# First attention: the first map's scale moves from the probabilities into the matrix that turns them

## The chip, the cores and the metric

The kernel runs on one core of one Trainium2 chip. The metric is the device time of one execution in microseconds (us). Three runs of the kernel before gave 2675.77, 2674.84 and 2675.65 us, a median of 2675.65.

The engines are named as in the profile: PE is TensorE (PEld its weight loads), DVE is VectorE, ACT is ScalarE, POOL is GpSimd, SP the engine that issues the weight DMAs.

## The reference

Two transformer blocks on 512 tokens of width 1024. The part that is changed is the first block's attention, which subtracts a second softmax map from a first:

```python
s = jnp.einsum('bqhpd,bkhpd->bphqk', qi, k).astype(jnp.float32) * scale + bias   # p = 0, 1: two maps
p = jax.nn.softmax(s, axis=-1)
w = p[:, 0] - lam * p[:, 1]
return jnp.einsum('bhqk,bkhd->bqhd', w.astype(v.dtype), v)
```

There are 8 heads, 512 queries and 512 keys, two maps a head, 32 wide for queries and keys, 64 wide for values. `lam` is one number, computed from four small vectors. `bias` falls with the distance between query and key, with a slope of the head's own. After the attention come a norm for each head, a pool branch, a short convolution, an output projection and a feed-forward; the second block follows with three more attentions and a layer of retrieved experts.

## The kernel before

The kernel is written engine by engine: each engine has its own program, and semaphores order them. Nothing is scheduled by a planner; what stands in a program's loop is the order on that engine.

The first attention, `attention("diff")`, runs over 32 units: 8 heads by 4 blocks of 128 queries. A unit passes through the engines like this (u is the unit's number):

- PE, `scores(u)` (L718 to L721): six products of a part of the queries with the keys, three for each map, into two PSUM banks.
- DVE, `logits(u)` (L1594): for each map one custom instruction that adds the distance bias and keeps the smallest value of each row.
- ACT (L1149): two exponentials. The first map's goes to `S[2 + u % 2]` in SBUF, the second map's to a PSUM bank. Each also gives its row sum, in a column of the small tile `small`.
- DVE, `normalise(u)` (L1599 to L1617): the reciprocals of both sums (L1611); the second map times its reciprocal and minus lambda (L1615, PSUM to PSUM); the first map times its reciprocal, plus that (L1616, into `S[4 + u % 2]`, which raises `p_ready`).
- PE, `turns(u)` (L736): four transposes of 128 x 128 against the identity, into the PSUM bank that the second map stood in.
- ACT (L1161): a copy of the turned map to SBUF.
- PE, `values(u)` (L747): the product with the values, four fp32 products of 128 rows. ACT copies a head's result out after its fourth unit (L1168).

In each round of its loop, PE does `scores(u)`, then `keep_busy(u)`, then `turns(u - 2)`, then `values(u - 3)`. `keep_busy` (L783) makes `BUSY` products of 512 columns into a PSUM bank that nobody reads. DVE does `logits(u)`, then `normalise(u - 1)`. ACT does the two exponentials of u, the copy of u - 1, and in every second round a `modulation` (L1180).

The modulation is other work that the stage carries along. Sixteen slabs of the matrix `w_ada` come by DMA into two places of `raw`. POOL multiplies a whole slab, 128 x 2048 numbers, with the row of the condition (`pool.tensor_tensor(w, w, c_rows, ALU.mult)`, L488; both inputs and the output lie in SBUF), ACT sums it up (L1180), and then SP may load the next slab but one into that place. POOL has nothing else to do in this stage. Before and after the stage it splits weight slabs into two parts (L462, L467).

The names: `arena` and `tab` are tiles in SBUF (`S[...]` are pieces of `arena`, the identity is a piece of `tab`), `small` is a SBUF tile of single columns, `banks` is PSUM.

Of the kernel before, what the change touches and what calls it, by code (L numbers as in the profile page):

```python
# [6 lines left out]
P = 128  # L7
# [6 lines left out]
FFN_GROUPS = (8, 8, 6)  # L14
HEADS = 8
HD = 64
BUSY = 3
STAGE_FILL = 3
HEAD_BUSY = 4
MEM = 256  # L20
# [42 lines left out]
ALU = mybir.AluOpType  # L63
# [39 lines left out]
def build(nc, x_in, stream, cols_in, tables_in, mem_in, keys_in, u_rows, v_rows, out):  # L103
# [3 lines left out]
    with ExitStack() as ctx:  # L107
# [32 lines left out]
        small = sb("small", [P, 88])  # L140
# [5 lines left out]
        bank = [two_banks[i // 2][:, 512 * (i % 2):512 * (i % 2) + 512] for i in range(8)]  # L146

        def at(start, *shape):
            size = 1
            for n in shape:  # L150
                size *= n
            v = arena[:, start:start + size]
            if len(shape) == 2:
                v = v.rearrange("p (a b) -> p a b", b=shape[1])
            if len(shape) == 3:
                v = v.rearrange("p (a b c) -> p a b c", b=shape[1], c=shape[2])
            return v

        ident, mean_all, mean_64, mean_128 = (tab[:, i * P:(i + 1) * P] for i in range(4))
# [6 lines left out]
        S = [at(512 * i, 512) for i in range(8)]  # L166
# [80 lines left out]
        act_step, dve_step = sem("act_step"), sem("dve_step")  # L247
# [90 lines left out]
        L_SLOTS = {_kind: [S[0], S[1]] for _kind in BRANCHES}  # L338
        L_SLOTS["diff"] = [S[0], S[1], at(12288, 512), at(12800, 512)]
        recip_counts = at(512 * 6, 1024)  # L340

        def ada_rows(slab):

# [191 lines left out]
        def _(pe):  # L535
# [3 lines left out]
            mm = pe.matmul  # L539
# [160 lines left out]
            def attention(kind):  # L700
# [30 lines left out]
                def turns(u):  # L731
                    h, q = us[u]
                    take(p_ready)
                    b = turn()
                    for j in range(a["k1"](q) - a["k0"](q)):
                        last = pe.transpose(bank[6 + b][:, P * j:P * j + P], S[4 + u % 2][:, P * j:P * j + P], ident)  # L736
                    last.then_inc(turn_ready[b], 1)

# [65 lines left out]
            for g in range(2):  # L804
                b = work()
                for r in range(2):
                    last = mm(bank[4 + b][64 * r:64 * r + 64, :], c_("w_pool", 64 * g, 64)[64 * r:64 * r + 64, :],
                              S[g][64 * r:64 * r + 64, :], start=True, stop=True, skip_group_check=True)
# [5 lines left out]
            b = work()  # L814
            for i in range(4):
                take(square_ready)
                for q in range(QT):
                    last = mm(head_root(b, i)[:, P * q:P * q + P], S[i][:, P * q:P * q + P], mean_64,
                              start=q == 0, stop=True, skip_group_check=True)
# [34 lines left out]
            for br in BRANCHES:  # L854
                features_on_partitions("A", 1)
                if br == "fox":
                    b = lin()
# [6 lines left out]
                elif br == "swa":  # L864
# [3 lines left out]
                    b = lin()  # L868
# [18 lines left out]
                for m in range(4):  # L887
                    b = lin()
                    last = product(bank[b][:, :], [(w_tile(slot, 512 * k + P * m), act_tile("B", k))
                                                   for k in range(4)])  # L890
# [36 lines left out]
            for h in range(HEADS):  # L927
# [5 lines left out]
                for q in range(QT):  # L933
                    b = work()
                    for half in range(2):
                        last = mm(bank[4 + b][:, KEYS * half:KEYS * half + KEYS],
                                  peer_q[:, h % 2, half, P * q:P * q + P], keys[:, 2 * h + half, :],
                                  start=True, stop=True)
# [6 lines left out]
            for k in range(KD):  # L945
# [3 lines left out]
                last = mm(to, lo, ident_r[:, :], start=False, stop=True, skip_group_check=True)  # L949
            last.then_inc(rows_ready, 1)  # L950
            for q in range(QT - 1):
                b = turn()
                for i in range(3):
                    last = pe.transpose(bank[6 + b][:, P * i:P * i + P], picks[:, q, i, :], ident)
# [29 lines left out]
            for q in (QT - 1, *range(QT - 1)):  # L984
                for m in range(KD):
                    last = mm(two_banks[q][:, P * m:P * m + P], X[:, m, P * q:P * q + P], ident, start=m % 4 == 0, stop=False,
                              skip_group_check=True)
# [474 lines left out]
        def _(dve):  # L1462
            take = Taken(dve).take
            at_ = {"tile": 0, "work": 0, "turn": 0, "exp": 0, "normed": 0}
            own = [0]

            def step(ins):

                own[0] += 1
                ins.then_inc(dve_step, 1)  # L1470
                dve.wait_ge(dve_step, own[0])
# [88 lines left out]
            def attention(kind):  # L1560
                a = att(kind)
                us = units(a)
                n0, e0 = at_["turn"], at_["exp"]
                i = 0

                def logits(u):
                    nonlocal i
                    h, q = us[u]
                    w = P * (a["k1"](q) - a["k0"](q))
                    if q == 0 and kind == "fox":  # L1570
                        b, n = work()
                        dve.tensor_copy(ck[:, h % 2, :], bank[4 + b][:, :]).then_inc(work_free[b], 1)
                        dve.wait_ge(work_free[b], n)
                    if q == 0 and kind == "swa":
                        step(dve.scalar_tensor_tensor(out=swa_bias[:, h % 2, :], in0=swa_nd, scalar=2.0 ** -(h + 1),
                                                      in1=swa_mask, op0=ALU.mult, op1=ALU.add))
                    for p in range(a["parts"]):
                        places = len(L_SLOTS[kind])
                        L = L_SLOTS[kind][i % places][:, 0:w]
                        top = small[:, 24 + i % places:25 + i % places]  # L1580
                        b, n = work()
                        s = bank[4 + b][:, 0:w]
                        if i >= places:
                            dve.wait_ge(exp_ready, e0 + i + 1 - places)
                        first, times = 3.0e38, -1.0
                        if kind == "diff":
                            bias, times = dist[:, 384 - P * q:384 - P * q + T], 2.0 ** -(h + 1)
                        elif kind == "fox":
                            bias, times = ck[:, h % 2, 0:w], 1.0
                        elif kind == "swa":  # L1590
                            bias, first = swa_bias[:, h % 2, 256 - w:256], small[:, 48 + h:49 + h]
                        else:
                            bias = zero[:, :].to_broadcast([P, w])
                        dve.tensor_tensor_reduce(L, bias, s, times, first, ALU.add, ALU.min, top)\  # L1594
                            .then_inc(work_free[b], 1)
                        i += 1

                def normalise(u):
                    h, q = us[u]  # L1599
                    w = P * (a["k1"](q) - a["k0"](q))  # L1600
                    parts = a["parts"]
                    j = parts * u
                    dve.wait_ge(exp_ready, e0 + j + parts)
                    if u >= 2:
                        n = n0 + u - 2
                        dve.wait_ge(turn_ready[n % 2], n // 2 + 1)
                    sums = small[:, 28 + j % 4:28 + j % 4 + parts]
                    inv = small[:, 36 + 2 * (u % 2):36 + 2 * (u % 2) + parts]
                    if kind == "swa":
                        step(dve.tensor_tensor(sums, sums, small[:, 32 + j % 4:33 + j % 4], ALU.add))  # L1610
                    step(dve.reciprocal(inv, sums))  # L1611
                    p0 = p_place(kind, u, 0, n0)
                    if kind == "diff":
                        p1 = p_place(kind, u, 1, n0)
                        step(dve.tensor_scalar(p1, p1, inv[:, 1:2], small[:, 6:7], ALU.mult, ALU.mult))  # L1615
                        dve.scalar_tensor_tensor(out=S[4 + u % 2], in0=p0, scalar=inv[:, 0:1], in1=p1,  # L1616
                                                 op0=ALU.mult, op1=ALU.add).then_inc(p_ready, 1)  # L1617
                    else:
                        dve.tensor_scalar(S[4 + u % 2][:, 0:w], p0[:, 0:w], inv, None, ALU.mult).then_inc(p_ready, 1)

                for u in range(len(us) + 1):
                    if u < len(us):
                        logits(u)
                    if u >= 1:
                        normalise(u - 1)
                at_["turn"] += len(us)
                at_["exp"] += len(us) * a["parts"]
                skip(a["heads"] if kind == "diff" else a["heads"] + KD)
# [75 lines left out]
            for i in range(2):  # L1704
# [4 lines left out]
                                              op0=ALU.mult, op1=ALU.add))  # L1709
                step(dve.scalar_tensor_tensor(out=y, in0=conv_in[:, i, 2:2 + T], scalar=w[2], in1=y,  # L1710
                                              op0=ALU.mult, op1=ALU.add))
# [5 lines left out]
            for g in range(2):  # L1717
                u = pool_in[:, g, :]
                a, b = pool_sum[:, 0, :], pool_sum[:, 1, :]
# [10 lines left out]
            for g in range(2):  # L1730
                b, n = work()
# [21 lines left out]
            for i in range(5):  # L1753
                if i < 4:
# [3 lines left out]
                                             op0=ALU.mult, op1=ALU.mult).then_inc(whole_ready, 1)  # L1758
# [51 lines left out]
            for br in BRANCHES:  # L1810
                skip(4)
                if br == "fox":
# [4 lines left out]
                                             op0=ALU.mult, op1=ALU.min).then_inc(small_ready, 1)  # L1817
# [59 lines left out]
            for h in range(HEADS):  # L1877
                skip(2)
                for q in range(QT):
                    b, n = work()  # L1880
# [272 lines left out]
```

## Time and profile before

| what | value |
|---|---|
| median of three runs | 2675.65 us |
| the profiled execution | 2679.13 us |
| its span | 2677.3 us |
| mean granted clock of TensorE | 0.979 of full speed |
| PE busy | 2559.4 us, 96% of the span |
| POOL busy | 1788.6 us, 67% |
| DVE busy | 1514.0 us, 57% |
| ACT busy | 704.5 us, 26% |

The shares are means over a program of many stages. The first attention is the stretch from about 160 to 287 us, some 5% of the span. What happens in it has to be read from that stretch alone.

### The profile page before, as it was taken

What the parts mean: (1) busy time and instruction counts of PE and PEld (TensorE: products, weight loads), DVE (VectorE), ACT (ScalarE), POOL (GpSimd) and SP (SyncE); (2) the same over time, 40 slices, a digit from 0 to 9 for tenths busy, and PEclk for the clock granted to TensorE, in tenths of its full rate; (3) what the DMA queues carried; (4) which work ended last, traced back from release to release, by engine and by line L of the source; (5) the groups of instructions that cost most, each with busy time, mean ns of one, the idle gap of its engine ahead of it and who ended that gap; (6) DMA issues with size and microseconds to landing.
All of it is one profiled execution on the core that took longest, in us unless ns stands there. A gap on an engine that the chain in (4) does not pass through costs nothing.

```text
span 2677.3 us, 35908 instructions
## 1 busy us (share of the span) xinstructions
PE 2559.4 (96%) x12920; PEld 2151.3 (80%) x12920; DVE 1514.0 (57%) x3240; ACT 704.5 (26%) x1265; POOL 1788.6 (67%) x1315
## 2 busy tenths in 40 slices
PE   6999999999899999999989998999999999999999
PEld 5776778888776676677778898999999878888887
DVE  4557431121453335453558898787788276666665
ACT  2158320000232333423210011111112123333332
POOL 4836666676652252474656577999997678888885
PEclk9989999999998999999999998999999999999999
DMA  6223322222211011131223346899987899999995
GB/s 265 95 87 142 111 79 102 96 101 94 96 63 48 32 67 48 48 111 65 82 97 118 119 162 229 314 347 364 361 337 262 318 341 346 351 349 351 349 349 214
DMA packets 134764, 502.65 MB, mean 188 GB/s; under 512 B 11248, under 2 KB 53872, under 8 KB 103152
## 3 DMA queue, kind: packets, MB, share of 16 engines
q1 hardware_dynamic: 70832, 311.97, 31.9%
q0 software_dynamic: 36864, 134.23, 13.3%
q10 hardware_dynamic: 26944, 54.85, 5.4%
q8 instruction: 71, 1.16, 0.2%
q14 instruction: 53, 0.43, 0.0%
HBM read 448.58 MB, written 52.43 MB: 187 GB/s over the span
## 4 chain that ended last, share of the span: by engine, by line
PE 63%; POOL 10%; DVE 10%; DMA 8%; issue 5%; ACT 2%; ACTq 1%; SPq 0%; DVEq 0%; POOLq 0%
PE banks L589 9%; PE banks L590 9%; PE banks L591 9%; DMA raw<-weights 4%; POOL W_lo L524 4%; PE banks L914 3%; PE banks L916 3%; PE banks L915 3%; PE banks L747 3%; POOL W_lo L442 2%; PE banks L765 2%; PE banks L974 2%; PE banks L723 2%; POOL arena L498 2%; PE banks L766 2%
## 5 line engine op out<-in xcount | busy, mean ns | idle before, releaser
L467 POOL TENSOR_TENSOR W_lo<-raw,W_hi 128x512 fp32r<-128x512 f32 x376 | 494.3, 1325 | 0.0
L470 POOL TENSOR_TENSOR beat<-zero 128x1 f32<-128x1 f32 x94 | 19.8, 211 | 567.9 <-PE banks L767 218.7
L914 PE MATMUL banks<-A_hi,W_hi 128*128 128x384 f32 x1024 | 381.5, 373 | 1.4 <-issue 1.2
L916 PE MATMUL banks<-A_hi,W_lo 128*128 128x384 f32 x1024 | 347.2, 339 | 0.0
L915 PE MATMUL banks<-A_lo,W_hi 128*128 128x384 f32 x1024 | 345.8, 338 | 0.0
L442 POOL TENSOR_TENSOR W_lo<-raw,W_hi 128x2048 fp32r<-128x2048 f32 x65 | 299.5, 4607 | 5.2
L589 PE MATMUL banks<-A_hi,W_hi 128*128 128x512 f32 x680 | 268.6, 395 | 4.9 <-issue 4.9
L591 PE MATMUL banks<-A_hi,W_lo 128*128 128x512 f32 x680 | 265.4, 390 | 0.0
L590 PE MATMUL banks<-A_lo,W_hi 128*128 128x512 f32 x680 | 265.3, 390 | 0.0
L462 POOL CAST W_hi<-raw 128x512 fp32r<-128x512 f32 x376 | 249.4, 678 | 0.0
L1987 DVE TENSOR_TENSOR A_lo<-arena,A_hi 128x768 fp32r<-128x768 f32 x64 | 139.5, 2180 | 163.6 <-ACT A_hi L1442 163.4
L498 POOL DMA_INDIRECT arena<-v_rows,arena x128 | 147.8, 1154 | 75.2 <-DVE banks L1996 52.9
L914 PEld LDWEIGHTS banks<-A_hi,W_hi 128*128 128x128 f32 x1024 | 195.1, 191 | 2.1 <-issue 2.1
L915 PEld LDWEIGHTS banks<-A_lo,W_hi 128*128 128x128 f32 x1024 | 195.1, 191 | 0.0
L916 PEld LDWEIGHTS banks<-A_hi,W_lo 128*128 128x128 f32 x1024 | 193.5, 189 | 0.0
L450 POOL CAST W_hi<-raw 128x2048 fp32r<-128x2048 f32 x65 | 123.6, 1902 | 91.2 <-PE banks L916 71.6
L1996 DVE SCALAR_TENSOR_TENSOR banks<-arena,banks 128x1024 f32<-128x1024 f32 x128 | 164.3, 1284 | 6.8
L999 PE MATMUL banks<-B_hi,A_hi 128*128 128x512 f32 x384 | 152.4, 397 | 7.0 <-DVE A_lo L1987 6.7
L524 POOL TENSOR_TENSOR B_lo<-raw,B_hi 128x2048 fp32r<-128x2048 f32 x32 | 147.6, 4615 | 14.2 <-ACT B_hi L1435 13.9
L1411 ACT ACTIVATE arena<-banks 128x512 f32<-128x512 f32 x96 | 57.4, 598 | 377.4 <-PE banks L974 377.4
L589 PEld LDWEIGHTS banks<-A_hi,W_hi 128*128 128x128 f32 x680 | 128.1, 188 | 33.9 <-issue 7.7
L999 PE MATMUL banks<-W_hi,A_hi 128*128 128x512 f32 x384 | 150.7, 393 | 3.9 <-DVE A_lo L1987 3.9
(307 smaller groups left out, 6160.7 us busy)
## 6 DMA issues: line engine op xcount, KB each, us to landing
raw<-weights SPq DMA_DIRECT2D x237, 1024.0 KB, 4.8
gelu_dram<-B_plain ACTq DMA_DIRECT2D x64, 384.0 KB, 7.1
gates_dram<-arena ACTq DMA_DIRECT2D x48, 512.0 KB, 9.8
arena<-gelu_dram SPq DMA_DIRECT2D x32, 768.0 KB, 8.5
arena<-gates_dram SPq DMA_DIRECT2D x32, 768.0 KB, 11.3
arena<-weights SPq DMA_DIRECT2D x4, 1024.0 KB, 14.4
X<-x_t SPq DMA_DIRECT2D x1, 2048.0 KB, 12.2
B_plain<-weights SPq DMA_DIRECT2D x2, 1024.0 KB, 18.6
```

Source lines behind the costliest of these rows:

```text
L442: pool.tensor_tensor(W_lo[:, s % 2, :], raw[:, s % 2, :], W_hi[:, s % 2, :].bitcast(F32), ALU.subtract)\
L462: pool.tensor_copy(W_hi[:, j, cols], raw[:, j, cols]).then_inc(slab_half, 1)
L467: return pool.tensor_tensor(W_lo[:, j, cols], raw[:, j, cols], W_hi[:, j, cols].bitcast(F32), ALU.subtract)
L498: pool.indirect_dma_start(got[k % n_got], None, rows, bass.IndirectOffsetOnAxis(ap=index[:, k:k + 1].bitcast(U32), axis=0))\
L524: pool.tensor_tensor(v_lo[p % 4], raw[:, s % 2, :], v_hi[p % 4].bitcast(F32), ALU.subtract)\
L589: mm(to, lh, rh, start=i == 0, stop=False)
L590: mm(to, lh, rl, start=False, stop=False)
L591: last = mm(to, ll, rh, start=False, stop=i == n - 1)
L914: mm(to, lh, rh, start=k == 0, stop=False)
L915: mm(to, lh, rl, start=False, stop=False)
L916: last = mm(to, ll, rh, start=False, stop=k == KD - 1)
L999: mm(to, lh, rh, start=False, stop=False, skip_group_check=True)
```

## The change

`BUSY` goes from 3 to 2. In the first attention, DVE no longer scales both maps. It forms a column `ratio`, the second map's reciprocal times minus lambda times the first map's sum, and adds the second map times `ratio` to the unscaled first map. The first map's reciprocal goes into a new 128 x 128 tile `turner`, the identity times that column, and PE's turn is now a plain fp32 matrix product with `turner` in place of a transpose against the identity. `turner` has two places in `arena`. The other attentions share the code of `normalise`, and their instructions stay as they were.

```diff
-BUSY = 3
+BUSY = 2
...
+        turner = at(13312, 2, P)
...
                     for j in range(a["k1"](q) - a["k0"](q)):
+                        if kind == "diff":
+                            last = mm(bank[6 + b][:, P * j:P * j + P], S[4 + u % 2][:, P * j:P * j + P], turner[:, u % 2, :],
+                                      start=j == 0, stop=True, skip_group_check=True)
+                            continue
                         last = pe.transpose(bank[6 + b][:, P * j:P * j + P], S[4 + u % 2][:, P * j:P * j + P], ident)
...
-                    step(dve.reciprocal(inv, sums))
+                    own[0] += 1
+                    dve.reciprocal(inv, sums).then_inc(dve_step, 1)
                     p0 = p_place(kind, u, 0, n0)
                     if kind == "diff":
                         p1 = p_place(kind, u, 1, n0)
-                        step(dve.tensor_scalar(p1, p1, inv[:, 1:2], small[:, 6:7], ALU.mult, ALU.mult))
-                        dve.scalar_tensor_tensor(out=S[4 + u % 2], in0=p0, scalar=inv[:, 0:1], in1=p1,
+                        ratio = small[:, 41 + u % 2:42 + u % 2]
+                        dve.wait_ge(dve_step, own[0])
+                        step(dve.scalar_tensor_tensor(out=ratio, in0=inv[:, 1:2], scalar=small[:, 6:7], in1=sums[:, 0:1],
+                                                      op0=ALU.mult, op1=ALU.mult))
+                        dve.tensor_scalar(turner[:, u % 2, :], ident, inv[:, 0:1], None, ALU.mult)
+                        dve.scalar_tensor_tensor(out=S[4 + u % 2], in0=p1, scalar=ratio, in1=p0,
                                                  op0=ALU.mult, op1=ALU.add).then_inc(p_ready, 1)
```

On DVE, one unit of the first attention in the kernel before, from a unit's logits to the instruction that raises `p_ready`:

```order
L1594 ISA arena,small<-arena,banks 128x512
L1594 ISA small 128x1
L1594 ISA arena,small<-arena,banks 128x512
L1594 ISA small 128x1
L1611 RECIPROCAL small<-small 128x2
L1615 TENSOR_SCALAR banks<-banks,small 128x512
L1616 SCALAR_TENSOR_TENSOR arena<-arena,small,banks 128x512
```

The same place in the changed kernel:

```order
L1599 ISA arena,small<-arena,banks 128x512
L1599 ISA small 128x1
L1599 ISA arena,small<-arena,banks 128x512
L1599 ISA small 128x1
L1617 RECIPROCAL small<-small 128x2
L1623 SCALAR_TENSOR_TENSOR small<-small 128x1
L1625 TENSOR_SCALAR arena<-tab,small 128x128
L1626 SCALAR_TENSOR_TENSOR arena<-banks,small,arena 128x512
```

One instruction over 512 columns from PSUM to PSUM is gone; `ratio` (L1623) and `turner` (L1625) are new, and these two have all their inputs and their outputs in SBUF.

On PE, one round of the loop in the kernel before, from the scores to the values:

```order
L591 MATMUL banks<-A_hi,B_lo 128x512
L783 MATMUL banks<-A_hi 128x512 x3
L736 MATMUL banks<-tab,arena 128x128 x4
L747 MATMUL banks<-arena 64x128 x4
L589 MATMUL banks<-A_hi,B_hi 128x512
```

The same round in the changed kernel:

```order
L592 MATMUL banks<-A_hi,B_lo 128x512
L788 MATMUL banks<-A_hi 128x512 x2
L738 MATMUL banks<-arena 128x128 x4
L752 MATMUL banks<-arena 64x128 x4
L590 MATMUL banks<-A_hi,B_hi 128x512
```

The order is the same; there is one unread product fewer, and the four turns (L738) read `turner` in `arena` in place of the identity in `tab`.

## Rows read from the trace of the kernel before

**Rows 1.** Chain that ended last, first attention: start us, us, what.

```profile
187.43 2.18 ACT raw L1180 x4
...
217.65 2.18 ACT raw L1180 x4
...
221.47 0.83 DVE banks L1615
...
223.13 0.66 PE banks L736 x4
...
225.70 0.89 PE banks L783 x3
...
228.94 0.90 PE banks L783 x3
229.84 0.61 PE banks L736 x4
...
246.48 2.18 ACT raw L1180 x4
...
275.31 2.18 ACT raw L1180 x4
```

**Rows 2.** Groups, 165.5 to 285.5 us: busy, mean ns | idle before, releasers.

```profile
L488 POOL TENSOR_TENSOR raw<-raw,arena 128x2048 f32<-128x2048 f32 x16 | 73.2, 4578 | 70.4 <-DMA raw<-weights 40.9 <-ACT arena L1187 29.5
...
L747 PE MATMUL banks<-arena 128*64 128x128 f32 x248 | 35.5, 289 | 0.0
...
L736 PE MATMUL banks<-tab,arena 128*128 128x128 f32 x128 | 21.0, 289 | 8.1 <-DVE arena L1616 8.1
```

**Rows 3.** Timeline, one normalise: start us, us, engine, line [idle before].

```profile
205.54 0.17 DVE L1611 RECIPROCAL small<-small 128x2 f32<-128x2 f32 x1 [1.87 <-ACT banks L1149]
...
205.74 0.82 DVE L1615 TENSOR_SCALAR banks<-banks,small 128x512 f32<-128x512 f32 x1
...
206.59 0.75 DVE L1616 SCALAR_TENSOR_TENSOR arena<-arena,small,banks 128x512 f32<-128x512 f32 x1
...
207.40 0.88 PE L736 MATMUL banks<-tab,arena 128*128 128x128 f32 x4 [1.11 <-DVE arena L1616]
```

**Rows 4.** Timeline, PE after the attention: plain fp32 products, then two 512-column products.

```profile
288.26 3.81 PE L818 MATMUL banks<-tab,arena 128*128 128x128 f32 x32 [1.52 <-ACT arena L1233]
...
292.14 0.39 PE L626 MATMUL banks<-B_lo,W_hi 128*128 128x512 f32 x1
...
292.37 0.40 PE L627 MATMUL banks<-B_hi,W_lo 128*128 128x512 f32 x1
```

**Rows 5.** Timeline, a small DVE instruction beside a POOL cast, at two places.

```profile
36.42 1.17 POOL L462 CAST W_hi<-raw 128x512 fp32r<-128x512 f32 x2
36.49 0.16 DVE L1678 SCALAR_TENSOR_TENSOR gs<-mod,banks 128x8 f32<-128x8 f32 x1
...
284.95 0.61 POOL L462 CAST W_hi<-raw 128x512 fp32r<-128x512 f32 x1
285.09 0.49 DVE L1668 SCALAR_TENSOR_TENSOR gs<-mod,col 128x8 f32<-128x8 f32 x1
```

**Rows 6.** Instructions of a line: ns min/median/max, first and last start, forms.

```profile
L1610 DVE TENSOR_TENSOR small<-small x32: 152/156/927, 1020.4 to 1111.8; 128x1 f32<-128x1 f32 x32
...
L1663 DVE CAST ident_r<-tab x1: 216/216/216, 14.9 to 14.9; 128x128 fp32r<-128x128 f32 x1
```

**Rows 7.** Timeline, a DVE instruction beside a POOL instruction of 2048 columns.

```profile
1550.67 4.95 POOL L442 TENSOR_TENSOR W_lo<-raw,W_hi 128x2048 fp32r<-128x2048 f32 x1
...
1551.45 4.45 DVE L1908 TENSOR_SCALAR arena<-arena 128x512 uint32<-128x512 uint32 x1
```

**Rows 8.** Timeline, the first two products of POOL and the first unit.

```profile
165.14 9.08 POOL L488 TENSOR_TENSOR raw<-raw,arena 128x2048 f32<-128x2048 f32 x2 [29.48 <-ACT arena L1187]
...
168.13 0.82 DVE L1615 TENSOR_SCALAR banks<-banks,small 128x512 f32<-128x512 f32 x1
```

**Rows 9.** Windows of 2 us: busy (instructions) of PE, PEld, DVE, ACT, POOL; PEclk, DMA.

```profile
208.00:210.00 2.00, 2.00 (x10) 1.57 (x8) 1.93 (x5) 1.68 (x4) 1.00 (x1) 0.50 0.12 49
```

More of the change, by code:

```diff
@@ L1614, in normalise @@
                         p1 = p_place(kind, u, 1, n0)
-                        step(dve.tensor_scalar(p1, p1, inv[:, 1:2], small[:, 6:7], ALU.mult, ALU.mult))
-                        dve.scalar_tensor_tensor(out=S[4 + u % 2], in0=p0, scalar=inv[:, 0:1], in1=p1,
+                        ratio = small[:, 41 + u % 2:42 + u % 2]
[4 more added lines that the diff above has]
+                        dve.scalar_tensor_tensor(out=S[4 + u % 2], in0=p1, scalar=ratio, in1=p0,
                                                  op0=ALU.mult, op1=ALU.add).then_inc(p_ready, 1)
                     else:
+                        dve.wait_ge(dve_step, own[0])
                         dve.tensor_scalar(S[4 + u % 2][:, 0:w], p0[:, 0:w], inv, None, ALU.mult).then_inc(p_ready, 1)
```

## The prediction

> **What bounds the kernel now.** I read the chain that ended last first, then the groups of the first attention, then its timeline. The change touches that stage alone, and what follows waits for its end, so the question is how long the 32 units take.
>
> The chain shows a pattern that repeats [rows 1]: from one mark of the modulation to the mark eight units later are 246.48 - 217.65 = 28.83 us, and 28.83 us again, so 3.60 us a unit, or 7.21 us for two units and one slab of modulation. The reader is to see that no single engine holds the chain. In four units (14.4 us) it goes through ACT's exponentials, one normalise on DVE (L1615 and its successor), two turns on PE (0.66 and 0.61 us), and two groups of unread products (0.90 us). DVE's chain from exponential to turn and PE's own round take turns.
>
> POOL does not stand in that chain. The groups show what it does [rows 2]: 16 products of a slab, 4.578 us each, 73.2 us of the 120, with pauses for the next slab's DMA of 40.9 us over 14 of them, so 2.9 us between two. That is one product for every two units. POOL has slack, and its product matters here only for what it holds while it runs.
>
> **The change part by part.** The sum is made against the profiled execution, 2679.13 us, which stands 3.48 us over the median of the three runs, 2675.65.
>
> *DVE's arithmetic.* Before, from the reciprocal's start to the end of L1616 are 206.59 + 0.75 - 205.54 = 1.80 us [rows 3]. After: reciprocal 0.20 (start to next start), `ratio` 0.20 (an instruction of that form on a few columns takes 0.16 [rows 5], and its result is waited for, like the reciprocal's), `turner` 0.22 (128 x 128 from SBUF to SBUF, 216 ns [rows 6]), the last one 0.75 as before: 1.37 us. That gives back 0.43 us a unit, if nothing stops the two new instructions.
>
> *What stops them.* `ratio` has two tensor inputs in SBUF. The trace has that very form beside a POOL instruction [rows 5]: L1678 on 8 columns, with one input in PSUM, starts in the middle of a POOL cast and takes 0.16 us. L1668, also 8 columns, with both inputs in SBUF, starts at 285.09, and takes until 285.58, which is when POOL's cast ends (284.95 + 0.61 = 285.56). On one column L1610, two inputs in SBUF too, takes 156 ns in the median of 32 runs, and 927 at most [rows 6]. `turner` has one tensor input, but reads SBUF and writes SBUF. L1908 is of that form [rows 7]: it takes 4.45 us and ends at 1555.90, just after POOL's instruction of 2048 columns (1550.67 + 4.95 = 1555.62). So both new instructions wait until a running POOL instruction is over, and the one that runs in this stage is 4.58 us long. The old ones did not wait: L1615 and L1616 have an operand in PSUM, and at 168.13, in the middle of a product, L1615 took its 0.82 us [rows 8].
>
> The Trainium skill states the rule in its page "SBUF — State Buffer", section "Who interferes with whom": a VectorE instruction with two SBUF inputs, or one in a two-port mode such as `tensor_scalar` can enter, shares a port pair with GpSimd, and whichever issues first keeps the pair for its whole instruction while the other is blocked. This speaks against the change, and rows 5 to 7 agree.
>
> *Price of the stops.* DVE works in order, so a stopped normalise also holds the next unit's logits, and with them PE's next scores; ACT's exponentials and copy wait in turn, and the turn of the stopped unit. A product catches one normalise as a rule: the gap behind it is 2.9 us, and 7.21 - 4.58 = 2.63 us are free in two units, in which a second normalise finds room for itself but two do not. A normalise that comes at no special time in the product waits half of it on average, 2.29 us. DVE gives back 2 x 0.43 = 0.86 us over the two units.
>
> *PE.* A turn by transposes is one instruction for each 128 x 128 piece: 128 in 32 units. The plain fp32 values are eight in the trace where the code writes four: 248 in 31 units [rows 2]. So the new turn is eight instructions. Plain fp32 products of that shape follow each other at 3.81 / 32 = 0.12 us [rows 4], so four more are +0.48 us a turn. The unread product that goes gives back one step of 512 columns, 292.37 - 292.14 = 0.23 us [rows 4]. Of the two units of one product, PE rests in the stop before one turn, which covers the other's round; on the path stands the stopped unit: +0.48 - 0.23 = +0.25 us.
>
> *Steady state.* 2.29 - 0.86 + 0.25 = +1.68 us a product, for the 14 products behind the first two: +23.5 us.
>
> *The start.* The first two products run back to back, 165.14 to 174.22, and unit 0 is ready for `ratio` at 168.13 [rows 8]. `ratio` waits for the end of the first (169.72), `turner` then for the end of the second. The unit is done at 174.22 + 0.22 + 0.75 = 175.2; before it was at 168.13 + 1.60 = 169.7 (from L1615's start to the end of L1616, 207.34 - 205.74 [rows 3]). +5.5 us.
>
> Sum: 23.5 + 5.5 = +29.0 us. 2679.13 + 29.0 = 2708.1 on the profile's clock, 2675.65 + 29.0 = 2704.7 us as median.
>
> *Bounds.* No row shows two engines in this rhythm, so the mean wait is the open size. At the low end the stops fall early in no product, and what DVE gives back covers them: only the start's +5.5 is left, 2681. At the high end each product stops a normalise at its very beginning, 4.58 - 0.86 + 0.25 = 3.97 us, 55.6 + 5.5 = +61, 2737. I take the middle, since the rows show no reason why a unit should be ready at either end. PE's clock adds a little in between: a rest of 1.11 us before L736 [rows 3] was followed by a stretch at 0.50 of the granted clock, the lower of its two levels, 1.2 GHz [rows 9], and the eight units around it took 217.65 - 187.43 = 30.22 us in place of 28.83: 1.4 us each time, which I don't add.
>
> **The rivals.**
>
> *The lock does not reach so small instructions here.* For it: the old instructions ran 32 times beside the same products unhindered, and half of L1610's runs or more were short [rows 6]. Against it: L1668, of the same form on 8 columns [rows 5]. Then the chain decides: in four units DVE's -0.43, two turns +0.96, two groups of unread products -0.46, +0.07 in all, eight times: +0.6 us, 2676.2.
>
> *Faster.* The units fall into the 2.6 us between products, and the new turn stays at four instructions: its place is PE between p_ready and ACT's copy, and it decides when L738 counts 128 and not 256. Then each four units save 0.43 + 0.46 = 0.89 us, eight times: -7.1 us, 2668.5. For it: DVE's path to the turn is in the chain once in four units, and shorter. Against it: 248 instructions for the values [rows 2], and a free stretch too short for two units.
>
> *PE at half clock.* Rests of 2 us and more before half the turns let the granted clock fall to 0.50, as in [rows 9], for half of the stage. A round of PE takes 228.94 - 225.70 = 3.24 us at full clock [rows 1]; 6.5 at half, and 0.5 more with the longer turn at that clock: +3.4 us on 16 units, 54 us over the stops' 29, 2759. For it: the rest that was enough was short. Against it: the eight units behind that place are back at 28.83 us [rows 1], so the clock came back soon.
>
> **How the numbers follow.** About 0.2% (5 us) is what a measurement of this kernel tells from no change. Forecast, stops by POOL's products: 0.80, with the bounds 2681 to 2737 as its range. No lock: 0.08. Faster: 0.04. Half clock: 0.08. The range leaves out the three rivals, 0.20. Slower by over 0.2%: 0.80 + 0.08 = 0.88; within: 0.08; faster: 0.04.
>
> **What would show it.** In the changed kernel's trace, of `ratio` (L1623) about half the 32 should take 0.16 us and the rest up to 4.6, each ending with a product of POOL; of `turner` (L1625) a few the same, the first above all. L738 should count 256. The stage, from 160 us on, should end some 29 us after 287; DVE should show some 2.29 x 14 + 6 = 38 us of such waiting, and PE rests before L738. The products of POOL themselves should stay at 4.58 us, with longer pauses between. It is wrong if no `ratio` is longer than 0.3 us, if the units keep 3.60 us, or if time moves in any stage other than the first attention.

## The result, and the profile after

| | before | after |
|---|---|---|
| median | 2675.71 us (6 runs) | 2707.52 us (6 runs, 2696.03 to 2710.42) |
| the profiled execution | 2679.13 us | 2708.11 us |
| its span | 2677.3 us | 2706.3 us |
| mean granted clock | 0.979 | 0.973 |
| start of the heads' norm product, behind the first attention | 288.26 us [rows 4] | 322.58 us |

The ratio after to before is 1.0109, 95% interval 1.0097 to 1.0121: slower by 31.8 us. The prediction was 2704.7 us, range 2681 to 2737.

The first attention starts at the same place in both (the first logits at 162.40 and 162.48 us). It ends 34.3 us later. The row that says so is the one that answers to L818 in [rows 4], in the timeline of PE of the changed kernel:

```profile
322.58 3.81 PE L823 MATMUL banks<-tab,arena 128*128 128x128 f32 x32 [1.52 <-ACT arena L1238]
```

From there to the end of the span are 2383.7 us after and 2389.0 before. I ascribe these 5 us to no part of the change. In the profiled executions of the runs below, none of which touches anything behind this point, the same stretch took 2378 to 2386 us; the kernel before without POOL's product had 2382.1, and with two unread products 2381.0.

Now the new instructions. All instructions of their lines in the changed kernel: ns min/median/max, first and last start.

```profile
L1623 DVE SCALAR_TENSOR_TENSOR small<-small x32: 218/220/4510, 168.2 to 314.9; 128x1 f32<-128x1 f32 x32
...
L1625 DVE TENSOR_SCALAR arena<-tab,small x32: 285/286/4635, 169.8 to 315.9; 128x128 f32<-128x128 f32 x32
```

The reader is to see the distance between median and maximum. `ratio` works on a single column and takes 0.22 us, but once it took 4.51. Summed over the trace, 13 of 32 `ratio` are longer than their minimum by more than 0.05 us, by 24.4 us together, and 3 of 32 `turner`, by 8.9 us. The timeline of the changed kernel shows what they waited for: two products of POOL (L489) with the instruction of DVE that each stopped, and PE's next turn (L738).

```profile
211.85 4.54 POOL L489 TENSOR_TENSOR raw<-raw,arena 128x2048 f32<-128x2048 f32 x1 [2.27 <-DMA raw<-weights]
211.90 4.51 DVE L1623 SCALAR_TENSOR_TENSOR small<-small 128x1 f32<-128x1 f32 x1
...
217.44 1.57 PE L738 MATMUL banks<-arena 128*128 128x128 f32 x8 [3.08 <-DVE arena L1626]
...
231.22 4.63 DVE L1625 TENSOR_SCALAR arena<-tab,small 128x128 f32<-128x128 f32 x1
231.23 4.54 POOL L489 TENSOR_TENSOR raw<-raw,arena 128x2048 f32<-128x2048 f32 x1 [5.84 <-DMA raw<-weights]
```

211.85 + 4.54 = 216.39, and `ratio` ends at 216.41. 231.23 + 4.54 = 235.77, and `turner` ends at 235.85. POOL's product keeps its length; DVE stands. PE rests 3.08 us before the turn that follows, and that turn, in which the granted clock falls to 0.50 (at 218.03), takes 1.57 us.

Now the chain of waits of the changed kernel at the first unit, start us, us, what, cut to the long pieces:

```profile
168.17 1.59 DVE small L1623
...
170.02 4.17 issue
174.19 0.75 DVE arena L1626
```

From 168.17 on DVE stands in it until POOL's first two products are over (165.18 to 174.19). The 4.17 us called "issue" is most of `turner`'s stop (169.79 to 174.27): here the stop shows in the chain as waiting for nothing that the profile knows. The groups of the stage, 165.5 to 320.5 us (busy, mean ns, then idle before and releasers), answer to [rows 2]:

```profile
L489 POOL TENSOR_TENSOR raw<-raw,arena 128x2048 f32<-128x2048 f32 x16 | 72.9, 4557 | 100.7 <-DMA raw<-weights 71.2 <-ACT arena L1192 29.5
L738 PE MATMUL banks<-arena 128*128 128x128 f32 x256 | 42.5, 319 | 22.3 <-DVE arena L1626 22.3
```

L738 counts 256. PE's idle time before the turn grew from 8.1 to 22.3 us, and POOL's pauses for its slab's DMA from 40.9 to 71.2 us over 14, so 5.1 us each: the products are as long as before and further apart.

One thing went differently from what I had counted. The window of 220 to 250 us of the changed kernel (busy and instructions of PE, PEld, DVE, ACT, POOL; then the granted clock, DMA share, GB/s):

```profile
220.00:250.00 30.00, 26.85 (x153) 20.21 (x153) 21.11 (x48) 19.03 (x44) 13.65 (x3) 0.81 0.25 80
```

The granted clock is 0.81 where the kernel before had 1.00. Over the whole stage the clock stood at its lower level, 1.2 GHz, for 52.1 us; before for 18.0. Behind the start there are five falls, 30.7 us, and each came during a rest of PE of 1.6 to 3.1 us ahead of a turn, or within 0.6 us behind it.

### The profile page after: what moved, and what is told of

Its sections match the earlier page's. It is cut to its first block, busy times and chain, and to the rows that moved or that the text cites. A ratio compares the mean times of both kernels' runs of the same rounds, so it can differ in the third digit from the quotient of the medians.

```text
span 2706.3 us, 36126 instructions
## 1 busy us (share of the span) xinstructions
PE 2580.0 (95%) x13013; PEld 2172.4 (80%) x13013; DVE 1535.3 (57%) x3272; ACT 705.1 (26%) x1265; POOL 1788.4 (66%) x1315
## 4 chain that ended last, share of the span: by engine, by line
PE 55%; POOL 14%; DVE 11%; DMA 9%; issue 6%; ACT 2%; ACTq 0%; SPq 0%; DVEq 0%; POOLq 0%
PE banks L590 9%; PE banks L592 9%; PE banks L591 9%; POOL B_lo L525 4%; DMA raw<-weights 4%; POOL W_lo L443 4%; PE banks L752 3%; PE banks L770 2%; POOL arena L499 2%; PE banks L724 2%; PE banks L919 2%; PE banks L920 2%; PE banks L921 2%; POOL W_hi L451 2%; PE banks L771 2%
## 6 DMA issues: line engine op xcount, KB each, us to landing
B_plain<-weights SPq DMA_DIRECT2D x2, 1024.0 KB, 18.4
```

## The experiments

The theory (P): POOL's product holds up `ratio` and `turner`, and the change costs what these waits cost. The rivals: the longer plain turn costs it (T), or the granted clock, fallen because an unread product is missing, does (C). All medians with their interval are in the table; "stage" is the time from the first logits to the heads' norm product, "half clock" the part of it at 1.2 GHz, "waits" the time of `ratio` and `turner` over their shortest, all three from the one profiled execution, which can stand some us off the median: e5's (2688.05 us) is the fastest of its four, e11's (2673.75) the second slowest of its five.

| kernel | median us | ratio to before, 95% | stage | half clock | waits |
|---|---|---|---|---|---|
| before | 2675.71 | | 125.9 | 18.0 | |
| after | 2707.52 | 1.0109 (1.0097 to 1.0121) | 160.1 | 52.1 | 24.4 + 8.9 |
| e1 product in four pieces | 2680.68 | 1.0019 (1.0009 to 1.0030) | 135.1 | 16.3 | 8.5 + 11.8 |
| e2 product of one column | 2672.51 | 0.9990 (0.9980 to 1.0000) | 128.0 | 15.1 | 0 |
| e3 the same in the kernel before | 2675.85 | 1.0006 (0.9996 to 1.0015) | 126.0 | 18.0 | |
| e4 three unread products | 2708.48 | 1.0135 (1.0117 to 1.0153) | 159.1 | 48.6 | 24.5 + 4.5 |
| e5 `ratio` in another form | 2697.15 | 1.0086 (1.0070 to 1.0103) | 144.3 | 24.9 | 0 + 26.0 |
| e6 both in another form | 2676.51 | 0.9998 (0.9988 to 1.0008) | 129.9 | 16.4 | 0 |
| e7 kernel before, two unread products | 2680.64 | 1.0020 (1.0009 to 1.0030) | 134.9 | 45.0 | |
| e8 changed kernel, transposes | 2710.77 | 1.0129 (1.0112 to 1.0146) | 161.7 | 79.4 | 28.0 + 17.0 |
| e9 e6 with one unread product | 2678.64 | 1.0005 (0.9994 to 1.0015) | 135.2 | 35.1 | 0 |
| e10 e6 with none | 2687.06 | 1.0032 (1.0017 to 1.0048) | 135.6 | 43.0 | 0 |
| e11 e6 with transposes | 2668.18 | 0.9969 (0.9951 to 0.9987) | 126.0 | 29.9 | 0 |
| e12 no `turner`, three unread products | 2669.60 | 0.9973 (0.9964 to 0.9982) | 118.7 | 12.5 | 0 |

Every ratio is against the kernel before on the same chip, whose median was 2675.3 to 2677.9 us.

### e1: POOL's product in four pieces

```diff
-                pool.tensor_tensor(w, w, c_rows, ALU.mult).then_inc(ada_times_c, 1)
+                for piece in range(4):
+                    m, a = piece // 2, 512 * (piece % 2)
+                    pool.tensor_tensor(w[:, m, a:a + 512], w[:, m, a:a + 512], c_row[:, a:a + 512], ALU.mult)\
+                        .then_inc(ada_times_c, 1)
```

> The changed kernel, with POOL's product of a slab in four pieces of 512 columns in place of one of 2048. Theory P (the new ratio and turner wait for the end of whatever POOL instruction is running, and nothing else of the change costs much): no stop of ratio or turner is longer than about 1.5 us, their waits sum to some 10 us in place of 33, and the time falls from 2707.5 to between 2678 and 2690 us. Theory C (with one unread product fewer PE rests more, and the fallen clock is the loss): same unread products, so 2700 to 2710 us. Theory T (the turn of eight instructions on PE sets the pace): PE is unchanged, 2700 to 2710 us.

The instructions of POOL's product, of `ratio` (L1626) and of `turner` (L1628) in e1:

```profile
L491 POOL TENSOR_TENSOR raw<-raw,arena x64: 1252/1281/1315, 166.2 to 287.2; 128x512 f32<-128x512 f32 x64
...
L1626 DVE SCALAR_TENSOR_TENSOR small<-small x32: 219/220/1376, 169.2 to 291.0; 128x1 f32<-128x1 f32 x32
...
L1628 DVE TENSOR_SCALAR arena<-tab,small x32: 285/286/1282, 170.0 to 291.3; 128x128 f32<-128x128 f32 x32
```

The longest stop follows the length of POOL's instruction: 4.51 and 4.64 us became 1.38 and 1.28, with the same work on POOL. Of the 31.8 us 5 are left. T and C fall as main causes, since the turn and the unread products are those of the changed kernel. One number missed: I had expected some 10 us of waiting, and there are 20.3. Four pieces follow each other without a pause, so `ratio` gets in at the end of one piece and `turner` stands through the next one: the twelve stopped `turner` take 1.23 to 1.28 us, about the whole of a piece.

### e2 and e3: the product on one column, in the changed kernel and in the kernel before

```diff
-                pool.tensor_tensor(w, w, c_rows, ALU.mult).then_inc(ada_times_c, 1)
+                pool.tensor_tensor(w[:, 0, 0:1], w[:, 0, 0:1], c_row[:, 0:1], ALU.mult).then_inc(ada_times_c, 1)
```

> The changed kernel, in which POOL multiplies one column of a slab in place of 2048, so the modulation is left unscaled. Theory P: no stop is left (ratio and turner at their shortest, 0.22 and 0.29 us), the granted clock falls no more often than before the change, and the time is 2676 to 2680 us, the chain's own sum of about +0.6 us and some 1 us for a ratio and turner that are longer than predicted. Theories C and T: 2700 to 2710 us, since PE's work is as in the changed kernel.

> The same left out in the kernel before, as the control for the run above. All theories: no instruction of DVE in this attention waits for POOL there, and POOL's product is not in the chain, so 2673 to 2677 us, no difference that can be told. If it gains more than 3 us, POOL's product costs something else, and the run above has to be read against this one.

In both the modulation is left unscaled. `ratio` and `turner` in e2:

```profile
L1623 DVE SCALAR_TENSOR_TENSOR small<-small x32: 219/220/222, 168.9 to 284.1; 128x1 f32<-128x1 f32 x32
...
L1625 DVE TENSOR_SCALAR arena<-tab,small x32: 285/286/288, 169.1 to 284.3; 128x128 f32<-128x128 f32 x32
```

No instruction is longer than its shortest by more than 4 ns. The stage takes 128.0 us, 2.2 more than before, and the median, 2672.5, came out 3.5 us below the low end of what I had expected. e3 is the control: without the product the kernel before stays where it was, so POOL's product costs nothing by itself. It costs 35 us only together with the changed normalise (2707.5 against 2672.5).

### e4: three unread products

```diff
-BUSY = 2
+BUSY = 3
```

> The changed kernel with BUSY back at 3. Theory P: the stops stay (sum of waits about 33 us), and the third unread product costs between nothing, where PE rests anyway, and 7 us: 2703 to 2715 us. Theory C: the clock holds as before the change and most of the loss goes: 2676 to 2690 us. Theory T: PE's round gets 0.23 us longer in 32 units, 2710 to 2716 us.

`ratio` and `turner` in e4, and its window of 220 to 250 us:

```profile
L1623 DVE SCALAR_TENSOR_TENSOR small<-small x32: 219/220/4456, 168.3 to 312.2; 128x1 f32<-128x1 f32 x32
...
L1625 DVE TENSOR_SCALAR arena<-tab,small x32: 285/286/4485, 169.9 to 313.6; 128x128 f32<-128x128 f32 x32
```

```profile
220.00:250.00 30.00, 27.23 (x157) 20.75 (x157) 21.51 (x51) 19.47 (x44) 14.29 (x4) 0.83 0.30 107
```

The third unread product does not bring the time back, and the clock still falls: behind the start there are three stretches at half clock, 27.3 us, in place of five, 30.7, beside rests of 2.6 to 2.8 us, each of which has a stop in it. While the stops are there, the count of unread products is not what decides.

### e5 and e6: the same values in forms that POOL does not stop

e5 forms `ratio` with one tensor input and two scalar columns. e6 also gives `turner` an accumulating output that nobody reads.

```diff
-                        step(dve.scalar_tensor_tensor(out=ratio, in0=inv[:, 1:2], scalar=small[:, 6:7], in1=sums[:, 0:1],
-                                                      op0=ALU.mult, op1=ALU.mult))
-                        dve.tensor_scalar(turner[:, u % 2, :], ident, inv[:, 0:1], None, ALU.mult)
+                        step(dve.tensor_scalar(ratio, inv[:, 1:2], small[:, 6:7], sums[:, 0:1], ALU.mult, ALU.mult))
+                        dve.tensor_scalar(turner[:, u % 2, :], ident, inv[:, 0:1], None, ALU.mult, ALU.add, accum_out=small[:, 43:44])
```

> The changed kernel, with ratio made by an instruction of one tensor input (the reciprocal times two columns given as scalars) in place of two tensor inputs. Theory P with the port rule for one instruction at a time: ratio is never stopped (all 32 at 0.25 us or less); turner, which reads and writes SBUF, takes the stops over, up to 4.6 us each, sum of waits 25 to 40 us, so the time stays at 2698 to 2712 us. Rival (ratio alone, with its two inputs, is what waits; turner was stopped only three times in the changed kernel): sum of waits under 10 us, 2677 to 2685 us.

> As the run above, and turner is made by the form that also writes a sum of its row (an accumulator that nobody reads), which by the port rule uses no second port. Theory P: no stop on either, turner a little longer than 0.29 us, no fall of the clock in the attention behind its start, 2675 to 2682 us. If the accumulating form waits as well: turner up to 4.6 us, 2698 to 2712 us, and the rule for that form does not hold here.

`ratio` and `turner` in e5:

```profile
L1623 DVE TENSOR_SCALAR small<-small x32: 272/273/275, 169.4 to 300.9; 128x1 f32<-128x1 f32 x32
...
L1624 DVE TENSOR_SCALAR arena<-tab,small x32: 285/288/4618, 169.8 to 301.2; 128x128 f32<-128x128 f32 x32
```

and in e6 (L1624 is one call and shows as two instructions):

```profile
L1623 DVE TENSOR_SCALAR small<-small x32: 272/273/277, 169.5 to 285.9; 128x1 f32<-128x1 f32 x32
...
L1624 DVE TENSOR_SCALAR_CACHE_REDUCE arena<-tab,small x32: 345/346/348, 169.8 to 286.2; 128x128 f32<-128x128 f32 x32
L1624 DVE DVE_READ_ACCUMULATOR arena<-tab,small x32: 82/83/85, 170.1 to 286.4; 128x1 f32 x32
```

One normalise of e6 inside a product of POOL:

```profile
227.35 4.57 POOL L489 TENSOR_TENSOR raw<-raw,arena 128x2048 f32<-128x2048 f32 x1 [3.45 <-DMA raw<-weights]
...
230.97 0.27 DVE L1623 TENSOR_SCALAR small<-small 128x1 f32<-128x1 f32 x1
...
231.28 0.35 DVE L1624 TENSOR_SCALAR_CACHE_REDUCE arena<-tab,small 128x128 f32<-128x128 f32 x1
```

In e5 `ratio` is 0.05 us longer and is never stopped, though 10 of the 32 start and end inside a product, but the stops move on to `turner`, the next instruction: 13 of 32, 26.0 us. Taking away one of two stopped instructions that stand in a row saves only a third: 2697 us, just below the low edge of the expectation. In e6 POOL multiplies as in the changed kernel, 9 of the 32 `ratio` and 9 of the 32 `turner` start and end inside a product, none is stopped, and the time is that of the kernel before. This is the sharpest evidence for P: the same values on the same engines beside the same product, the forms of two instructions differ (and a read of the accumulator is added), and 31 us are gone.

The Trainium skill, page "SBUF — State Buffer", section "Who interferes with whom", says that a VectorE instruction with at most one SBUF input, outside the modes that use two ports, does not contend with GpSimd, and that the `tensor_scalar` which writes out its accumulator does not enter these modes. e6's `turner` agrees (9 of 9 inside a product not stopped). e5's `ratio` has one tensor input and agrees with the first as far as the rows go (10 of 10); which mode it ran in they do not show.

### e7, e9 and e10: fewer unread products where nothing is stopped

e7 is the kernel before with `BUSY = 2`, e9 and e10 are e6 with `BUSY = 1` and `BUSY = 0`.

> The kernel before with BUSY at 2 alone. Chain of before: two groups of unread products in four units, 0.23 us each, eight times: at most 3.7 us less, 2671 to 2676 us, and the clock falls about as often. Theory C (the unread product holds the clock up): more stretches at half clock in the attention, 2680 us or more.

> The version with unstopped ratio and turner (2676.5 us), with BUSY at 1. Chain: two groups of unread products in four units, 0.23 us each, eight times: at most 3.7 us less, 2672 to 2676 us, if the clock holds because a turn is now eight plain products. If the unread products are what holds the clock (as they did in the kernel before, where BUSY 2 cost 5 us): stretches at half clock in the attention, 2680 us or more.

> As the run above, with no unread product. If plain turns hold the clock by themselves: 2668 to 2675 us. If not: several stretches at half clock, 2680 to 2695 us.

Windows of 220 to 250 us of e7, and of 190 to 220 us of e9:

```profile
220.00:250.00 30.00, 26.98 (x137) 18.46 (x136) 19.85 (x48) 23.63 (x54) 14.45 (x5) 0.77 0.39 141
```

```profile
190.00:220.00 30.00, 27.54 (x161) 20.84 (x160) 18.45 (x64) 23.35 (x54) 15.81 (x4) 0.83 0.39 141
```

In the kernel before the third unread product is worth its place: without it the clock falls five times behind the start in place of once, the stage takes 9.0 us longer, and the median 0.2%. A fall in the timeline of e7, PE's turns alone:

```profile
224.23 0.65 PE L736 MATMUL banks<-tab,arena 128*128 128x128 f32 x4 [1.44 <-DVE arena L1616]
...
229.13 1.05 PE L736 MATMUL banks<-tab,arena 128*128 128x128 f32 x4
```

PE rests 1.44 us before the first of these turns, the granted clock is 0.50 from 225.04 to 231.87, and the next turn takes 1.05 us in place of 0.60. 27.0 us more at half clock went with 9.0 us more of stage, 0.34 us for each; what the missing product gives back is still in this, so the price of the clock alone is rather higher. In e9, rests of 1.2 to 1.3 us went ahead of four of five falls, in e10 rests of 1.8 to 2.7. e9's time cannot be told from before and lies between its two expectations; e10, 0.3% slower, is as expected if plain turns alone do not hold the clock. e6 has the two unread products of e7, but had no fall behind the start. Its turn differs, and its normalise too; e8 and e11 ask for the turn.

### e8 and e11: the turn by transposes again

```diff
-                            last = mm(bank[6 + b][:, P * j:P * j + P], S[4 + u % 2][:, P * j:P * j + P], turner[:, u % 2, :],
-                                      start=j == 0, stop=True, skip_group_check=True)
+                            last = pe.transpose(bank[6 + b][:, P * j:P * j + P], S[4 + u % 2][:, P * j:P * j + P], ident)
```

e8 is this alone, e11 this on top of e6. `turner` is still formed in both.

> The changed kernel with the turns by transposes against the identity again; ratio and turner are still made, but turner is not used, so the first map's scale is missing in the result. Theory P: the stops stay (sum of waits 25 to 35 us), and 0.48 us less in a turn takes off 0 to 15 us: 2693 to 2708 us. Theory T (the longer turn is the loss): 2676 to 2682 us.

> The version with unstopped ratio and turner, BUSY 2, and the turns by transposes against the identity (turner is made but not used, so the first map's scale is missing in the result). By the sums of the prediction the shorter turn takes off 0.48 us where it is in the chain, sixteen times: 2669 to 2675 us. If a plain turn is what holds the clock with two unread products: stretches at half clock as in the kernel before with BUSY 2, 2678 to 2686 us.

A turn in e8's timeline, and its window of 190 to 220 us:

```profile
218.46 1.12 PE L738 MATMUL banks<-tab,arena 128*128 128x128 f32 x4 [3.20 <-DVE arena L1625]
```

```profile
190.00:220.00 30.00, 23.89 (x127) 16.49 (x126) 25.82 (x55) 20.29 (x45) 13.64 (x3) 0.80 0.34 126
```

T falls: with the short turn back, e8 is not faster than the changed kernel (and e6, with the long turn, is not slower than before). e8 missed its expectation: 45.0 us of waits in place of 25 to 35, and 2710.8 us. It has 79.4 us at half clock against 52.1, eight stretches in place of six. Where nothing is stopped, the short turn does gain: e11 is 0.3% faster than before, 0.8 us below its expectation, although in its profiled execution the clock fell twice behind the start (after rests of 1.3 and 2.1 us), which e6's did not. Two of e11's five executions have a mean clock of 0.982, as high as any of e6's, so these falls do not come every time. So the four more instructions of the plain turn cost PE's time, and in exchange they fill PE's rest. The same turn in e11 and in e6:

```profile
222.32 0.65 PE L738 MATMUL banks<-tab,arena 128*128 128x128 f32 x4 [1.17 <-DVE arena L1624]
```

```profile
225.46 1.16 PE L738 MATMUL banks<-arena 128*128 128x128 f32 x8 [0.68 <-DVE arena L1625]
```

What the runs without stops are ordered by is this rest ahead of the turn, which comes once in some four units. From 185 us on, the last unit's left out, its six cases were 0.43 to 0.56 us in e12, 0.59 to 0.72 in e2 and 0.67 to 0.85 in e6, with no fall of the clock beside them; 0.95 to 1.11 in the kernel before, with one; 1.16 to 1.29 in e11, with one; 1.16 to 1.31 in e9, 1.43 to 1.57 in e7 and 1.83 to 1.97 in e10, with four each. An unread product, a longer turn and a shorter normalise all shorten it. The parts of the change that I had priced apart belong together.

### e12: what is left of the idea

The changed kernel with e5's `ratio`, no `turner`, transposes and `BUSY = 3`.

> The changed kernel with turner left out altogether: the ratio by the form with one tensor input, PE's turn by transposes against the identity, three unread products a unit as in the kernel before. The first map's scale is left out of the output (the normalisation over a head's values that follows divides a common factor out, but for EPS). DVE's normalise is then reciprocal 0.20, ratio 0.31 to the next start, the last one 0.75, 1.26 us a unit in place of 1.80. Theory S (what decides the rest is only whether a stop by POOL's product and a falling clock are avoided): no ratio is stopped, the three unread products hold the granted clock as in the kernel before, eight units take 26.5 to 28 us in place of 28.83, and the time is 2662 to 2672 us. Rival C (with the shorter path on DVE the unread products no longer fill PE's rests, and half-clock stretches appear as with fewer of them): eight units 28 to 30 us, 2675 to 2682 us. Rival A (the rounds of ACT and PE set the pace, not the normalise): the clock holds and eight units stay at 28.5 to 29 us, 2673 to 2677 us.

`ratio` and the last instruction of the normalise in e12, its window of 220 to 250 us, and two marks of its chain eight units apart:

```profile
L1621 DVE TENSOR_SCALAR small<-small x32: 272/273/275, 169.4 to 275.4; 128x1 f32<-128x1 f32 x32
...
L1622 DVE SCALAR_TENSOR_TENSOR arena<-banks,small,arena x32: 750/751/752, 169.7 to 275.7; 128x512 f32<-128x512 f32 x32
```

```profile
220.00:250.00 30.00, 29.01 (x186) 20.25 (x185) 21.45 (x64) 28.14 (x64) 19.33 (x5) 1.00 0.42 151
```

```profile
214.56 2.18 ACT raw L1183 x4
...
242.00 2.18 ACT raw L1183 x4
```

Eight units take 27.44 us in place of 28.83 [rows 1], the clock does not fall behind the start, and the time is 2669.6 us, 0.9973 (0.9964 to 0.9982) of before: within what was expected of a kernel without stops and falls. It leaves the first map's scale to the norm that follows. A shorter normalise is worth some 7 us here once it is kept out of POOL's way and the clock is held.

## Why the prediction was right, and where it missed

**What is stopped, and by what.** Right. 12 of the 14 products behind the first two caught one normalise each, as predicted, and none caught two. `ratio` was hit 13 times (I had said about half of 32), `turner` three times; the first unit's stood 4.2 us, and one further on 4.35. e1, e2 and e6 show the cause from three sides: the length of POOL's instruction, its presence, and the form of DVE's.

**The price of the stops.** The mean wait, the open size, came out a little low: 26.6 us over the 14 products, 1.90 in place of 2.29, and 33.3 in all, not 38 (5.6 at the start, and 1.0 of the last unit beside a later instruction of POOL). The waits were not spread evenly. Four of the 14 were nearly whole products (4.1 to 4.4 us over the shortest), two were none. That the mean came near the half is in part luck: it is the rhythm of this kernel.

**DVE's arithmetic.** The sum held and its terms did not. `ratio` takes 0.22 and not 0.16, `turner` 0.29 and not 0.22 us. But an unhindered unit of the changed kernel goes from reciprocal to end in 1.38 us, where 1.37 was predicted, since `turner` overlaps its follower:

```profile
218.52 0.16 DVE L1617 RECIPROCAL small<-small 128x2 f32<-128x2 f32 x1
218.71 0.22 DVE L1623 SCALAR_TENSOR_TENSOR small<-small 128x1 f32<-128x1 f32 x1
...
218.96 0.29 DVE L1625 TENSOR_SCALAR arena<-tab,small 128x128 f32<-128x128 f32 x1
...
219.16 0.74 DVE L1626 SCALAR_TENSOR_TENSOR arena<-banks,small,arena 128x512 f32<-128x512 f32 x1
```

**PE.** L738 counts 256, and at full clock a turn without a rest ahead took 1.05 to 1.16 us (x8; 1.05 at 222.57 us) where the one before took 0.60 to 0.66: +0.4 to +0.5. Right.

**The start.** Unit 0 was done at 174.94 us; predicted 175.2.

**The term that failed: the clock at nothing.** With the measured waits, the prediction's own sum for the stage is 26.6 - 14 x 0.86 + 14 x 0.25 + 5.5 = 23.6 us. The stage grew by 34.3. The step that failed is the one that named 1.4 us for each dip of the clock and did not add it. There are 34.1 us more at half clock. At the 0.34 us for each that e7 shows this is 11.6 us, at the rate of [rows 9] (1.4 for a stretch of 3.41) 14.0: about what is missing, 10.7. Two things on record speak for it. e5 kept 26.0 us of waits with only 6.9 us more at half clock, and there the same sum, 23.0 - 14 x 0.76 + 14 x 0.25 + 3.0 = 18.9 us (3.0 at the start, `ratio` 0.05 longer), needs no clock to meet the 18.4 by which its stage grew. And of the six executions of the changed kernel the fastest, 2696.03 us, has the highest mean clock, 0.979; the others have 0.973 to 0.975. Against a fixed price speaks e8: the same sum gives 29.7, its stage grew by 35.8, and 61.4 us more at half clock went with the difference, 0.10 us for each. So the fit is argued, not shown: no run kept all the stops and held the clock (e4 tried, and did not), and another split of the 10.7 stays open. What is shown is that without stops the falls of the changed kernel go too (e2, e6), so both belong to one cause. The rival "PE at half clock" foresaw falls behind the stops, but not their size: it put 16 rounds of 6.5 us, 104 us, at half clock, where 34.1 us were added, and 54 us on top, where some 11 are missing.

On the profile's clock 2708.1 us was predicted and 2708.11 measured. That closeness is luck: the waits were smaller and the clock dearer than predicted, and the stretch behind the stage was 5 us shorter in the profiled execution.

**The other rivals.** "No lock" asked what the change would cost without stops, +0.6 us, 2676.2; e6, which makes it so, measured 2676.5, with a stage 4.0 us longer, e2 2672.5 with 2.2. "Faster" needed the turn to stay at four instructions, and gave 7.1 us; e12, with such turns and no stops, gained 7.2 us in the stage, but with three unread products and a shorter normalise, so it is not a test of that sum.

## What to carry to other kernels

Ahead of any edit that gives DVE an instruction between SBUF and SBUF, look in the timeline for what POOL runs there. A new instruction of 0.2 us on the critical path can stand until the POOL instruction that it meets is over, and the old ones may have been fast because one operand lay in PSUM. Prefer the form that is not stopped (one tensor input with scalar columns, or the accumulating one) to moving the work; where two such instructions stand in a row, free both. Price unread products by the run and not by their instructions: here they were worth what the clock would lose, and another part of the same edit took over their work by filling the same rest.

## What the runs showed of the hardware

- A `scalar_tensor_tensor` on a single column with two SBUF inputs stands for the rest of a POOL instruction of 2048 columns, up to 4.51 us against a shortest of 0.218, and ends 0.01 to 0.02 us behind it; the 128 x 128 `tensor_scalar` ends 0.08 to 0.09 us behind it. The same value by `tensor_scalar` with two scalar columns took 0.27 us in all 32 cases each of e5, e6 and e12, of which 10, 9 and 13 lay wholly inside such a product.
- The accumulating `tensor_scalar` on 128 x 128 costs 0.06 us more than the plain one (0.346 against 0.286) and was not stopped in any of 32 cases in e6, 9 of which lay wholly inside a product.
- Rests of 1.2 to 1.6 us on PE were followed by stretches at 1.2 GHz in e7 and e9, but not each of them: four of six in either run, from 185 us on and without the last unit's. The prediction had one such case, 1.11 us [rows 3, 9]; five more rests of 0.95 to 1.11 us in the same stage had no such stretch behind them.
- With two unread products, the granted clock stayed at 2.4 GHz behind the start where the turn was eight plain fp32 products and PE's rests ahead of it, until the last unit's, were 0.67 to 0.85 us (e6). Where it was four transposes and these rests were 1.16 us and more, it fell (five times in e7, twice in the profiled execution of e11).
